# Pieces of a weight transfer 36 KB apart in DRAM instead of 32 KB

## What was changed

In the host's layout each unit of 128 rows x 1024 becomes 16 x 8 x 1024, and a ninth row of zeros is added to each group of 8. A unit so takes 576 KB of DRAM in place of 512 KB. The transfer reads rows 0 to 7 of each of the 16 groups, the same 512 KB, into the same slot.

```diff
@@ -352,7 +352,7 @@
             for v in (2 * u, 2 * u + 1):
                 if v >= 2 * NS:
                     sp.wait_ge(w_used, v - 2 * NS + 1)
-                sp.dma_start(wslot[:, v % (2 * NS), :], stream[v]).then_inc(w_in_s[v % (2 * NS)], 16)
+                sp.dma_start(wslot[:, v % (2 * NS), :], stream[v, :, 0:8, :]).then_inc(w_in_s[v % (2 * NS)], 16)
@@ -1376,7 +1376,8 @@
-    units = np.concatenate([c_.reshape(-1, 128, UC) for c_ in cols])
+    units = np.concatenate([c_.reshape(-1, 16, 8, UC) for c_ in cols])
+    units = np.concatenate([units, np.zeros_like(units[:, :, :1])], 2)
```

## What the kernel has to compute

```python
mod_x = jax.nn.silu(c) @ w_ada[l] + b_ada[l]            # w_ada (2048, 6144)
h_x = _rmsnorm(x, g_pre[l]) * (1 + sc_x) + sh_x
parts_x = _split_proj(h_x @ w_in[l])                    # w_in (2048, 14336)
...
ya = _conv_branch(xa, ba, ca, za, conv_w, on_grid) @ proj_a      # (1024, 2048)
...
y = (y @ glu_wa) * jax.nn.sigmoid(y @ glu_wb) * jax.nn.silu(zb)  # (1024, 1024) each
yb = y @ proj_b
yc = ((_fourier_mix(f) @ fourier_w) * jax.nn.silu(zc)) @ proj_c
m = g[..., 0, :] * ya + g[..., 1, :] * yb + g[..., 2, :] * yc
o = m @ w_out                                           # (2048, 2048)
return s + gate * _rmsnorm(o, g_post)
```

## Baseline

| | |
|---|---|
| time, two runs | 786.55 and 802.57 us |
| the profiled execution: its time, its span | 786.05 us, 784.2 us |
| TensorE busy, share of the span | 671.4 us, 86% |
| VectorE, GpSimd, ScalarE busy | 318.8, 225.8, 105.9 us |
| moved by DMA | 239.72 MB, mean 306 GB/s |
| spans of the 8 cores | 777.5 to 784.2 us |

### Its profile

How to read it: one execution, slowest core, us unless ns; L and a number is a source line. 1 busy time by engine, 2 the same in 40 slices (tenths; PEclk the granted TensorE clock), 3 DMA queues, 4 the chain that set the end, 5 groups by cost and what they waited for, 6 DMA issues and landing times.

```text
span 784.2 us, 9241 instructions; the slowest of 8 cores (777.5 to 784.2 us)
## 1 busy us (share of the span) xinstructions
PE 671.4 (86%) x3464; PEld 299.1 (38%) x3464; DVE 318.8 (41%) x835; ACT 105.9 (14%) x207; POOL 225.8 (29%) x325
## 2 busy tenths in 40 slices
PE   0599999887998999999799999999995686758764
PEld 0466534332443444454354564544442131112110
DVE  1274548950445445452542427525545451000001
ACT  4531000001201301011001101111011100000001
POOL 0620000142334645352431324352463200013100
PEclk9999999999998999999999999999998999998998
DMA  8999999999999899999977888999999999999994
GB/s 254 327 319 335 324 339 322 339 295 320 348 337 277 285 329 308 333 336 318 337 253 201 272 262 239 334 303 332 336 299 185 351 345 319 344 328 333 342 321 146
DMA packets 74609, 239.72 MB, mean 306 GB/s; under 512 B 9052, under 2 KB 14660, under 8 KB 73796
## 3 DMA queue, kind: packets, MB, share of 16 engines
q1 hardware_dynamic: 65472, 230.73, 90.8%
q10 hardware_dynamic: 7556, 5.78, 3.0%
q0 software_dynamic: 1536, 2.61, 1.6%
HBM read 233.35 MB, written 0.52 MB: 298 GB/s over the span
## 4 chain that ended last, share of the span: by engine, by line
PE 57%; DMA 36%; DVE 3%; SPq 2%; issue 1%; ACT 1%; ACTq 0%; DVEq 0%
DMA wslot<-stream 34%; PE acc L540 21%; PE up L492 10%; PE up L493 5%; PE states L570 4%; PE acc L538 4%; PE acc L436 3%; DMA U<-uS 2%; PE vturn L552 2%; PE states L588 2%; PE states L492 1%; PE up L458 1%; PE states L458 1%; PE turned L618 1%; SPq L355 1%; PE states L493 1%
## 5 line engine op out<-in xcount | busy, mean ns | idle before, releaser
L540 PE MATMUL acc<-wslot,ho 128*64 128x512 f32 x768 | 184.6, 609 | 17.7 <-DMA wslot<-stream 16.9
L1267 DVE TENSOR_TENSOR SE<-states,E 128x352 f32<-128x352 f32 x64 | 30.6, 519 | 256.3 <-PE states L570 256.3
L492 PE MATMUL up<-h,uslot 128*128 128x512 f32 x192 | 101.2, 609 | 0.0
L540 PEld LDWEIGHTS acc<-wslot,ho 128*64 128x64 f32 x768 | 48.6, 137 | 120.4 <-issue 76.9
L436 PE MATMUL acc<-wslot,cs 128*2 128x512 f32 x384 | 60.7, 604 | 14.3 <-DMA wslot<-stream 14.2
L906 POOL TENSOR_TENSOR Bp<-Bq,A 128x256 f32<-128x256 f32 x32 | 19.9, 623 | 146.9 <-PE vturn L552 146.9
L493 PE MATMUL up<-h,uslot 128*128 128x256 f32 x192 | 57.1, 379 | 0.0
L493 PEld LDWEIGHTS up<-h,uslot 128*128 128x128 f32 x192 | 36.6, 191 | 46.4 <-issue 46.4
L1344 DVE TENSOR_TENSOR o<-o,gate 128x512 f32<-128x512 f32 x2 | 1.4, 692 | 123.5 <-ACT sq L773 123.5
L540 PE MATMUL acc<-wslot,mT 128*64 128x512 f32 x128 | 34.5, 617 | 13.6 <-DMA wslot<-stream 12.9
L492 PEld LDWEIGHTS up<-h,uslot 128*128 128x128 f32 x192 | 34.9, 191 | 24.3 <-issue 20.6
(11 more groups left out here) (287 smaller groups left out, 891.6 us busy)
## 6 DMA issues: line engine op xcount, KB each, us to landing
wslot<-stream SPq DMA_DIRECT2D x408, 512.0 KB, 15.6
uslot<-u_stream SPq DMA_DIRECT2D x32, 256.0 KB, 13.4
xn<-x SPq DMA_DIRECT2D x4, 1024.0 KB, 13.3
U<-uS ACTq DMA_DIRECT2D x32, 79.5 KB, 10.8
U<-uS POOLq DMA_DIRECT2D x32, 79.5 KB, 8.2
cn<-ctx SPq DMA_DIRECT2D x2, 1024.0 KB, 21.5
bcs<-ssm_bc ACTq DMA_DIRECT2D x8, 256.0 KB, 7.4
dftw<-dft_w ACTq DMA_DIRECT2D x1, 512.0 KB, 25.7
```

The costliest lines, as they stand in the source:

```text
L492: mm(main, w, h[:, k, 0:T], start=(k == 0), stop=(k == KD - 1))
L540: last = mm(acc[64 * hh:64 * hh + 64, a % 2, :], xs(k), w[:, hh * 512:hh * 512 + 512], **f)
L1267: tt(SE[:, part, :].rearrange("p (c n) -> p c n", c=EXT), far_, E8[:, c, part, :].unsqueeze(2).to_broadcast([128, PB, 2 * NG, L]), ALU.mult)
```

## A guess before measuring

The kernel was taken as bound by its weight transfers where the change acts. A possible gain of 26 us, counted at a quarter, 6 us off 786.55 us, gave 781 us, range 760 to 796 us.

## Timing with the edit

The kernel now needs 17.4% more time.

The changed kernel takes 944.91 us (median of 12 runs, 923.76 to 999.34), the kernel before 800.34 us (median of 10, 786.0 to 805.13). Some executions of either kernel run longer at a lower granted clock; among the others the ratio of the two kernels is 1.1744, with a 95% interval of 1.1619 to 1.1869. The profiled execution took 954.49 us; its cores end far apart, at 855.2 to 952.7 us, where they had ended within 7 us of each other, and a spread of 31 to 134 us shows in every run of this kernel. Core by core the loss is 9% (core 4, 784.2 to 855.2 us) to 22% (core 2, 779.9 to 952.7 us); the metric takes the slowest.

The account below looks back on a forecast made before the run.

Parts of the forecast that it names:

- the time of a packet: Weight stream on queue 1: the one thing that can change, put at 174 ns for 3.5 KB, 20.3 GB/s an engine.
- the change only moves where the sixteen engines read at one moment: DRAM reads of the weight stream: from 32 KB apart to 36 KB apart, with no byte, packet, wait or issue removed.
- the rivals: Outcomes outside 2%, from weight reads in DRAM: faster by over 2%, chance 0.27; slower by over 2%, chance 0.12.
- the slower one: Weight reads falling less evenly over memory or cores' streams disturbing each other more: 17 us, or 803 us; chance 0.12.
- the transfer-bound 560 us: Time in which transfers set the pace: 4.6% or 26 us shorter at best rates, 3% or 17 us longer if slower.
- the rate of full stretches: Weight stream with engines full: 299 to 335 GB/s, tail pieces 317 to 348, so collisions in memory can cost little.
- Its spread of under 10%: Rates of the weight stream: so small a spread was said to show that engines colliding in memory cost little.
- the faster rival: Wherever engines are full, the spacing lifts the rate to 345 GB/s or so: near 762 us; chance 0.27.

## Looking back

### Why the prediction was wrong

The forecast was 781 us, within 760 to 796 us, with 12% for slower by over 2%. It came out at 944.91 us.

**What holds.** The kernel is bound by its transfers: the chain that ended last waited for weight slots in 34% of the span before and in 60% after. The change removes no byte, packet, wait or number of issues: both profiles show 65,472 packets and 230.73 MB on that queue. The prediction took the time of a packet for the one thing that can move, and it is what moved.

**The step that failed.** The prediction said that the change only moves where the sixteen engines read at one moment. It took the diff's source index for a change of addresses. The line `stream[v, :, 0:8, :]` also changes the number of blocks in which the source is described from 128 to 16, and that number made the packets 38 to 67% longer (a median of 220 to 265 ns in place of 159 ns). The range and the rivals were all about DRAM, the slower one at 3% of the transfer-bound 560 us with no row behind the 3%, and none could reach 17%.

**The main cause, in numbers.** Weight packets of 4 KB went from a median of 159 ns to 220 to 265 ns, because the source is described as 16 blocks of 8 rows. On the slowest core that is 199 us more of packet time on each of the 16 engines, and its span grew by 173 us. Why such a source is slow is in part inferred: most likely engines now meet at the same entries of SBUF, where an entry is the way by which transfers write a group of its partitions. Four comparisons lead there:

- With 16 blocks of 8 rows but the blocks 64 KB apart and no unused byte, the kernel took 952.25 us beside 797.58 us. With 8-row groups 36 KB apart but a plain pattern of 128 rows it took 807.59 us, a ratio of 1.0116 to before (0.9979 to 1.0253). The 36 KB are neither needed for the loss nor enough for it.
- With 32 blocks of 4 rows, each followed by an unused row, it took 798.02 us beside 797.58 us. Neither the pad nor the three-step source nor its longer issue (535 ns in place of 328 ns) is the cause; the 16 blocks of 8 are.
- With the old layout and two 64-row transfers for each of 128, it took 958.54 us beside 797.58 us; with as many transfers, each for all 128 partitions and half of the columns, it took 829.72 us, its median core 820 us where six of eight cores of the kernel before beside it took 779 to 787 us: 4 to 5% more. A loss of the same size follows from which partitions are filled together.
- With the same reads, a ring of 6 units in place of 12 and only the first 64 rows of each unit used in both, writing partitions 0 to 63 took 1193.98 us at a median of 324 ns a packet, and writing partitions 32 to 95 took 868.7 us at 159 ns. Only the destination differs, so the slowness of the first is on the writing side. 324 ns is twice 159 ns within 2%, as two engines at one entry would give.

**How the change makes them meet.** This part is an inference, since the trace names no engine for a packet. Suppose that each half of the partitions, 0 to 63 and 64 to 127, has eight entries, and that each entry serves 4 neighbouring partitions and the 4 that stand 32 above. Then the 128 rows can be dealt so that each engine writes 4 partitions and the 4 that stand 32 above, always at an entry of its own: 159 ns. If sixteen blocks of 8 rows give engine e the partitions 8e to 8e + 7 instead, those are two entries, each shared with the engine four further on, and an engine is slowed when the two are there together. How often that is can change in the course of a run: core 0 moved 358 GB/s from 720 to 820 us while core 2 stood at 241. The packets do not fall into two groups, though, and even in that stretch of core 0 the median was 182 ns and not 159 ns.

The Trainium skill states two things that this draws on. By the Trainium skill, "SBUF — State Buffer", section "Door 1: The DMA port swizzle", partitions with the same bits 2 to 4 and the same bit 6 share one of 16 ports, so 0 to 63 reach only 8 of them and 32 to 95 all 16; the trace agrees, with 202 GB/s and 324 ns against 159 ns. By the Trainium skill, "DMA: Bandwidth & Descriptors", section "The descriptor swizzle", engine 0 of a 128-partition transfer writes partitions 0 to 3 and 32 to 35; that a pattern of 32 blocks of 4 kept 159 ns and one of 16 blocks of 8 lost it agrees with such a dealing.

One rival stays open. Another dealing changes what each engine reads as well as what it writes: if it is as supposed, an engine's first row stood 16 KB from its neighbour's in the kernel before, not 32 KB as the prediction had it, and stands 36 KB away after. Both slow kernels with 16 blocks of 8 rows change the two together. The runs with other destinations show that the writing side alone can cost this much; none shows that it is all of the 17%.

**Where the prediction misread its own evidence.** It argued from the rate of full stretches, 299 to 335 GB/s with single pieces to 348, that little was to be won or lost in the memory. Its spread of under 10% holds for the 20 us pieces of the tail alone (317 to 348); from 520 to 620 us the engines were full at 299 GB/s, 14% below 348. Such rates could bound a gain, and no gain came. They could not bound a loss: that four packets in five took 159 ns says that little was lost in the old dealing, and it says nothing of what another one costs. A slip of little weight: the 762 us of the faster rival are neither 26 us off 786.55 us (760.5) nor what 345 GB/s would give (about 765).

**What did not cause the loss.** TensorE shows 750.1 us busy in place of 671.4 us, and a lower mean granted clock on the core profiled after (0.904 in place of 0.974 on the one before). But core 4 of the same execution, at 0.957, still took 855.2 us. And TensorE's part of the chain that ended last fell, from 57% of 784.2 us (447 us) to 34% of 952.7 us (324 us), while the waits for weights in it rose from 34% (267 us) to 60% (572 us). The chain by engine before, then after:

```profile
PE 57%; DMA 36%; DVE 3%; SPq 2%; issue 1%; ACT 1%; ACTq 0%; DVEq 0%
```

```profile
DMA 60%; PE 34%; DVE 2%; SPq 2%; issue 1%; ACT 0%; DVEq 0%; ACTq 0%
```

### What to carry to other kernels

Before padding or reshaping the DRAM side of a transfer, look at the pattern that the transfer ends up with. The number of blocks in its outermost step seems to decide how rows are dealt to the 16 engines, and 16 blocks of 8 rows cost 17% here where 128 rows or 32 blocks of 4 cost nothing measurable. A busy share does not show this, since full engines stay full; the duration of a packet at a known size does (159 ns against 220 to 265 ns). Fill all 128 partitions with each transfer: the same bytes in two transfers of 64 partitions took 958.54 us beside 797.58 us.

### What the runs showed of the hardware that was not expected

- The effect of the destination is very nearly a doubling: 4 KB packets at a median of 159 ns on partitions 32 to 95, at 319 to 326 ns on 0 to 63, with the same reads. Transfers of 64 rows that alternate between partitions 0 to 63 and 64 to 127 lie between, at 245 to 262 ns.
- Transfers meet others that were not changed: 2 KB packets, four in five of them of the untouched `u` stream, went from a median of 84 ns to 140 to 148 ns with the changed kernel, and to 161 to 171 ns when all weights went to partitions 0 to 63; with 32 to 95 they stayed at 84 ns.
- The cores, which had run within 7 us of each other, came apart by 97.5 us (855.2 to 952.7 us). The rate of one core drifts: core 0 moved 242 GB/s from 20 to 120 us and 358 GB/s from 720 to 820 us with its engines full in both. The kernel before had such rates only in single pieces: its best of 40 slices moved 346 to 372 GB/s on the eight cores. In that stretch the 4 KB packets of core 0 took 187 ns in the mean (median 182), where core 4 before had a mean of 194 ns from 620 to 700 us: a median of 159, but one in ten over 280 ns. What sets the rate was not tried. Core 0 after:

```profile
20.00:120.00 100.00, 82.52 (x442) 45.17 (x443) 40.56 (x126) 20.46 (x31) 17.16 (x3) 0.92 1.03 242
...
720.00:820.00 100.00, 76.16 (x310) 18.02 (x306) 9.98 (x25) 6.11 (x11) 12.25 (x8) 0.97 1.03 358
```

- A three-step source takes 535 to 537 ns to issue in place of 328 ns (medians of the kernels with 32 blocks of 4 and with 16 blocks of 8 after the pad). With 32 blocks of 4 rows that cost nothing that shows (798.02 us beside 797.58 us), in a kernel whose queue waits for slots anyway.
- A middle transfer of partitions 32 to 95 between two of 32 partitions each did not keep its 159 ns: 947.62 us, and at most 1% of the packets under 170 ns. The transfers in flight together seem to count, not each by itself.
